# A hybrid encoder layer with product-key experts: the first tile's coefficient matrix built among the query and pick steps, one of its one-hot matrices by ScalarE

### What does this kernel compute?

```python
def _peer(h, peer_wq, peer_keys, peer_u, peer_v):
    ...
        qh = (xb @ peer_wq).reshape(PEER_TOKEN_BLOCK, PEER_HEADS, 2, PEER_HALF)
        s = jnp.einsum('thcd,ckd->thck', qh, peer_keys)
        sv, si = lax.top_k(s, PEER_TOPK)
        cand = sv[:, :, 0, :, None] + sv[:, :, 1, None, :]
        cidx = si[:, :, 0, :, None] * N_KEYS + si[:, :, 1, None, :]
        ...
        top_s, pos = lax.top_k(cand, PEER_TOPK)
        eidx = jnp.take_along_axis(cidx, pos, axis=-1)
        g = jax.nn.softmax(top_s, axis=-1)
        u = jnp.take(peer_u, eidx, axis=0)
        act = jax.nn.gelu(jnp.einsum('thkd,td->thk', u, xb), approximate=False)
        coef = (g * act)
        vv = jnp.take(peer_v, eidx, axis=0)
        return jnp.einsum('thk,thkd->td', coef, vv)

def _layer(x, ...):
    h = _rmsnorm(x, norm1_g)
    proj = h @ w_in                              # q, k, v, a, gate
    ...                                          # stick-breaking attention; GLU, 31-tap conv, LayerNorm, silu
    x = x + jnp.concatenate([att, c], axis=-1) @ w_out
    x = x + _peer(_rmsnorm(x, norm2_g), peer_wq, peer_keys, peer_u, peer_v)
```

### Which lines change?

The 32 quads of the first tile (e = 0) leave the build and are laid among the 46 steps of the second pass that are a query, a pick step or a pick, 32/46 of a quad after each. They use coefficients, one-hot slots and turned picks of their own places in the arena, whose other tensors are put in another order so that what lies there is dead by then. For these quads ScalarE makes X by two functions, relu(1 - |iota - key|), and scales all of Y; VectorE makes only Y's comparison. Before its first work for them ScalarE waits for the stores of the second pass. The second tile is built after the last pick step as before, with a group of dots after every four quads instead of eight.

```diff
-BUILD_SHARE = (8, 16)
+BUILD_SHARE = (4, 16)
...
+    begin = out.index(("fence", "out", 1))
+    assert out.index(("coef", 0)) < begin
+    places = [i for i, it in enumerate(out) if i > begin and it[0] in ("query", "pickstep", "pick")]
+    built, mixed = 0, []
+    for i, it in enumerate(out):
+        mixed.append(it)
+        if i == begin:
+            mixed += [("split", 0), ("turnpicks", 0)]
+        if i in places:
+            upto = QUADS * (places.index(i) + 1) // len(places)
+            mixed += [("quad", 0, q) for q in range(built, upto)]
+            if built < QUADS == upto:
+                mixed.append(("quadend",))
+            built = upto
+    assert built == QUADS
+    out = mixed
...
-        for e in DENSE[G]:
+        for e in DENSE[G][1 - G:]:
...
-    for e in DENSE[0]:
-        out += [("split", e), ("turnpicks", e)]
+    out += [("split", 1), ("turnpicks", 1)]
...
+        cache_all = trunk_sb([P, 16, 512])
...
-        xy = [t.rearrange("p (w t k) -> p w t k", w=2, t=4) for t in (dense_sb(8 * P), dense_sb(8 * P), h_rows[:, 1, :])]
+        def one_hots(part):
+
+            return part.rearrange("p (w t k) -> p w t k", w=2, t=4)
+
+        late_xy = [one_hots(t) for t in (dense_sb(8 * P), dense_sb(8 * P), h_rows[:, 1, :])]
         y_last = dense_sb(D)
-        picksT = dense_sb(2 * 3 * P).rearrange("p (s w t) -> p s w t", s=2, w=3)
+        late_picks = dense_sb(2 * 3 * P).rearrange("p (s w t) -> p s w t", s=2, w=3)
+        o3 = P * NKEY
+        early_picks = dense_sb(3 * P).rearrange("p (w t) -> p w t", w=3)
+        early_xy = [one_hots(t) for t in (dense_sb(8 * P), dense_sb(8 * P), mflat[:, 0:8 * P])]
+        assert o3 <= 16 * 512 + 2 * NT * 512 + 4 * 8 * 46 + 1024 + 4 * 542 + 1024
+
+        def picks_of(e):
+
+            return late_picks[:, e % 2, :, :] if e else early_picks
+
+        def one_hot_slot(it):
+
+            return (late_xy if it[1] else early_xy)[quads.index(it) % XQ]
...
+                    if it[1] == 0:
+                        act.wait_ge(v_out, 16 * (DEC_B + NT - 1))
+                        wait_pass_stored(act, 1)
+                    nc.scalar.copy(picks_of(it[1]).rearrange("p w t -> p (w t)"),
                                    build_bank(it)[:, 0:3 * P]).then_inc(build_ev, 1)
+                    if it[1] == 0:
+                        act.wait_ge(build_ev, n)
+                        then(nc.scalar.mul(picks_of(0)[:, 1, :], picks_of(0)[:, 1, :], -1.0))
...
+                if e == 0:
+                    if m >= XQ:
+                        act.wait_ge(build_mm, built(quads[m - XQ]))
+                    x = one_hot_slot(it)[:, 0, :, :]
+                    for t in range(4):
+                        ins = nc.scalar.activation(x[:, t, :], iota_f[:, :], ACT.Abs,
+                                                   bias=picks_of(0)[:, 1, 4 * q + t:4 * q + t + 1])
+                    then(ins)
+                    then(nc.scalar.activation(x, x, ACT.Relu, scale=-1.0, bias=1.0))
                 act.wait_ge(xy_made, m + 1)
-                for t in range(BY_ACT):
-                    y = xy[m % XQ][:, 1, t, :]
-                    ins = nc.scalar.mul(y, y, picksT[:, e % 2, 2, 4 * q + t:4 * q + t + 1])
+                for t in range(BY_ACT if e else 4):
+                    y = one_hot_slot(it)[:, 1, t, :]
+                    ins = nc.scalar.mul(y, y, picks_of(e)[:, 2, 4 * q + t:4 * q + t + 1])
                 ins.then_inc(y_scaled, 1)
...
-                x, y = xy[m % XQ][:, 0, :, :], xy[m % XQ][:, 1, :, :]
-                first, second, c = (picksT[:, e % 2, w, t0:t0 + 4] for w in range(3))
-                v.tensor_tensor(x, second.unsqueeze(2).to_broadcast([P, 4, P]),
-                                iota_f[:, :].unsqueeze(1).to_broadcast([P, 4, P]), ALU.is_equal)
-                for t in range(BY_ACT, 4):
+                x, y = one_hot_slot(it)[:, 0, :, :], one_hot_slot(it)[:, 1, :, :]
+                first, second, c = (picks_of(e)[:, w, t0:t0 + 4] for w in range(3))
+                if e:
+                    v.tensor_tensor(x, second.unsqueeze(2).to_broadcast([P, 4, P]),
+                                    iota_f[:, :].unsqueeze(1).to_broadcast([P, 4, P]), ALU.is_equal)
+                by_act = BY_ACT if e else 4
+                for t in range(by_act, 4):
                     v.tensor_scalar(y[:, t, :], iota_f[:, :], first[:, t:t + 1], c[:, t:t + 1],
                                     ALU.is_equal, ALU.mult)
-                v.tensor_tensor(y[:, 0:BY_ACT, :], first[:, 0:BY_ACT].unsqueeze(2).to_broadcast([P, BY_ACT, P]),
-                                iota_f[:, :].unsqueeze(1).to_broadcast([P, BY_ACT, P]),
+                v.tensor_tensor(y[:, 0:by_act, :], first[:, 0:by_act].unsqueeze(2).to_broadcast([P, by_act, P]),
+                                iota_f[:, :].unsqueeze(1).to_broadcast([P, by_act, P]),
                                 ALU.is_equal).then_inc(xy_made, 1)
```

More of the change, by code:

```diff
@@ L287, in trunk_sb @@
             return part.rearrange("p (a b c) -> p a b c", a=shape[1], b=shape[2])
+        cache_all = trunk_sb([P, 16, 512])
         kT = trunk_sb([P, CC, NT * P])
         v_sb = trunk_sb([P, NT, AW])
[L291 to L298, removed]
         convS = trunk_sb([P, CC, DEC_B * (HIST + DEC_T)]).rearrange("p c (b w) -> p c b w", b=DEC_B)
         kc_more = trunk_sb([P, 2, 512])
+        convP = trunk_sb([P, CC, HIST + SEQ])
+        g2_bc = trunk_sb([P, D])
+        mixT_all = trunk_sb([P, DC * TMAX])
+        hT_all = trunk_sb([P, DC * TMAX])
+        q_or_top = trunk_sb([P, CC * TMAX])
+        wbuf = trunk_sb([P, 2, DC, 512])
+        work = trunk_sb([P, 4096])
         ident = sb("ident", [P, P])
@@ L379, in trunk @@
         lnr = work[:, CC * TMAX:CC * TMAX + TMAX]
-        qh = mflat[:, 0:2 * TMAX].rearrange("p (a t) -> p a t", a=2)
-        rest = mflat[:, 2 * TMAX:2 * TMAX + 3 * P].rearrange("p (a t) -> p a t", a=3)
+        qh = mflat[:, 8 * P + 7 * P:8 * P + 7 * P + 2 * TMAX].rearrange("p (a t) -> p a t", a=2)
+        rest = mflat[:, 8 * P + 7 * P + 2 * TMAX:DC * TMAX].rearrange("p (a t) -> p a t", a=3)
         x_third = kT[:, :, :].rearrange("p c t -> p (c t)")[:, 0:D]
@@ L1150, in quad @@
                 for t in range(4):
-                    ins = pe.matmul(b[:, t * P:(t + 1) * P], xy[m % XQ][:, 0, t, :], xy[m % XQ][:, 1, t, :],
+                    ins = pe.matmul(b[:, t * P:(t + 1) * P], one_hot_slot(it)[:, 0, t, :], one_hot_slot(it)[:, 1, t, :],
                                     start=(t == 0), stop=True, skip_group_check=True)
@@ L1435, in build_copy @@
                 if it[0] == "turnpicks":
-                    nc.scalar.copy(picksT[:, it[1] % 2, :, :].rearrange("p w t -> p (w t)"),
+                    if it[1] == 0:
+                        act.wait_ge(v_out, 16 * (DEC_B + NT - 1))
+                        wait_pass_stored(act, 1)
+                    nc.scalar.copy(picks_of(it[1]).rearrange("p w t -> p (w t)"),
                                    build_bank(it)[:, 0:3 * P]).then_inc(build_ev, 1)
+                    if it[1] == 0:
+                        act.wait_ge(build_ev, n)
+                        then(nc.scalar.mul(picks_of(0)[:, 1, :], picks_of(0)[:, 1, :], -1.0))
                     return
```

### What did one profiled run look like?

How to read it: one execution, slowest core, us unless ns; L and a number is a source line. 1 busy time by engine, 2 the same in 40 slices (tenths; PEclk the granted TensorE clock), 3 DMA queues, 4 the chain that set the end, 5 groups by cost and what they waited for, 6 DMA issues and landing times.

```text
span 2333.9 us, 18378 instructions
## 1 busy us (share of the span) xinstructions
PE 1801.5 (77%) x5999; PEld 1243.6 (53%) x5999; DVE 1608.5 (69%) x3483; ACT 375.3 (16%) x878; POOL 905.6 (39%) x787
## 2 busy tenths in 40 slices
PE   5969809978878689310066799999996599999999
PEld 2445704456666245210066566666665566666666
DVE  0562895967676559999999755565658976666664
ACT  1231002122213110000066200000007620000000
POOL 0000014644453535553533545454441354454442
PEclk9958958957767789655578899999998799999999
DMA  4503237996775687664733899999993479999998
GB/s 152 162 0 132 103 137 238 330 304 208 231 257 175 207 307 254 197 196 136 235 109 108 310 409 409 409 409 409 409 407 130 144 275 409 409 409 409 409 409 337
DMA packets 229799, 623.81 MB, mean 267 GB/s; under 512 B 62591, under 2 KB 71059, under 8 KB 229696
## 3 DMA queue, kind: packets, MB, share of 16 engines
q0 software_dynamic: 110592, 402.70, 47.0%
q1 hardware_dynamic: 118248, 216.79, 25.4%
q10 hardware_dynamic: 864, 3.15, 0.3%
HBM read 611.75 MB, written 11.04 MB: 267 GB/s over the span
## 4 chain that ended last, share of the span: by engine, by line
PE 44%; DVE 19%; ACT 2%; DMA 1%; issue 1%; POOL 0%; ACTq 0%; SPq 0%; PEldq 0%; DVEq 0%
PE ps L1165 38%; DVE rows L1777 7%; PE ps L1151 3%; PE ps L1094 1%; DVE arena L1807 1%; DVE arena L1812 1%; PE ps L1114 1%; ACT arena L1454 1%; DVE arena L1825 1%; DVE arena L1717 1%; DVE arena L1713 1%; DVE arena L1692 1%; DVE arena L1699 1%; DVE h_rows L1807 1%; DVE arena L1693 1%
## 5 line engine op out<-in xcount | busy, mean ns | idle before, releaser
L860 POOL DMA_INDIRECT rows<-in_peer_u_dram,idx x640 | 774.9, 1211 | 1272.0 <-DVE dots L1777 830.4
L1777 DVE CUSTOM_DVE_ANT_0 rows<-rows,h_rows 128x1024 f32<-128x1024 f32 x640 | 763.9, 1224 | 265.3 <-DMA rows<-in_peer_u_dram,idx 260.8
L1165 PE MATMUL ps<-arena 128*128 128x512 f32 x2048 | 883.0, 594 | 9.6 <-DMA arena<-in_peer_v_dram 6.9
L1165 PEld LDWEIGHTS ps<-arena 128*128 128x128 f32 x2048 | 604.8, 295 | 286.1 <-issue 11.0
L1825 DVE SCALAR_TENSOR_TENSOR arena<-rows,dots,arena 128x1024 f32<-128x1024 f32 x128 | 164.4, 1285 | 86.6 <-DMA rows<-in_peer_v_dram,idx 86.1
L924 PE MATMUL ps<-arena 128*128 128x512 f32 x400 | 177.7, 603 | 1.4 <-DVE arena L1567 1.4
L860 POOL DMA_INDIRECT rows<-in_peer_v_dram,idx x128 | 126.6, 989 | 126.3 <-DVE arena L1825 107.3
L1151 PE MATMUL ps<-arena 128*128 128x128 f32 x688 | 114.7, 322 | 62.2 <-ACT arena L1454 62.2
L1114 PE MATMUL ps<-arena 128*128 128x256 f32 (+1 forms) x512 | 156.5, 464 | 2.3 <-ACT arena L1393 2.3
L1151 PEld LDWEIGHTS ps<-arena 128*128 128x128 f32 x688 | 101.8, 228 | 74.2 <-issue 74.2
L1633 DVE SCALAR_TENSOR_TENSOR arena<-arena 128x128 f32<-128x128 f32 (+1 forms) x360 | 129.4, 435 | 0.8
(11 more groups left out here) (179 smaller groups left out, 1512.5 us busy)
## 6 DMA issues: line engine op xcount, KB each, us to landing
arena<-in_peer_v_dram SPq DMA_DIRECT2D x256, 512.0 KB, 6.8
arena<-in_w_in_dram SPq DMA_DIRECT2D x10, 2048.0 KB, 9.2
arena<-in_peer_wq_dram SPq DMA_DIRECT2D x8, 2048.0 KB, 10.2
rows<-in_peer_u_dram,idx POOLq DMA_INDIRECT x640, 9.1
arena<-in_w_out_dram SPq DMA_DIRECT2D x4, 2048.0 KB, 9.3
arena<-in_cache_k_dram SPq DMA_DIRECT2D x64, 128.0 KB, 7.3
arena<-in_cache_v_dram SPq DMA_DIRECT2D x32, 256.0 KB, 4.3
arena<-in_x_prompt_dram SPq DMA_DIRECT2D x8, 512.0 KB, 9.1
```

What stands on the lines that cost most here:

```text
L860: nc.gpsimd.indirect_dma_start(rows[:, (row + k) % SLOTS, :], None, table[0], bass.IndirectOffsetOnAxis(ap=idx[:, n * GRP + k:n * GRP + k ...
L1165: ins = pe.matmul(bank(2 * s + half), coefs[:, s, :, i], vring[:, n % VRING, 512 * half:512 * (half + 1)], start=(i == 0), stop=False, ski ...
L1777: v.tensor_tensor_reduce(rows[:, r % SLOTS, :], rows[:, r % SLOTS, :], h_rows[:, e % 2, :], 1.0, 0.0, ALU.mult, ALU.add, dots[:, n * GRP + ...
```

### How fast was the old version?

| what | value |
|---|---|
| time, median of 3 | 2330.2 us (2327.92 to 2332.88) |
| the profiled execution: time, span | 2335.86 us, 2333.9 us |
| busy: PE, DVE, ACT, POOL | 1801.5, 1608.5, 375.3, 905.6 us |
| chain that ended last: PE L1165, DVE L1777 | 38%, 7% of the span |
| dots, L1777: instructions, mean | 640, 1224 ns |
| Y of a quad's last token, L1810, mean | 343 ns |
| DVE busy in each 25 us from 950 to 1025 us (queries and picks) | 24.38, 24.73, 24.38 us |
| granted TensorE clock in the same slices | 0.77, 0.64, 0.64 |
| DVE busy in each 25 us from 1200 to 1275 us (build of the first pair) | 22.64, 22.87, 22.63 us |
| ACT busy from 1000 to 1025 us, and from 1225 to 1250 us | 0.00, 17.82 us |

### What was predicted before the run?

VectorE was taken to bound both places, the second pass's queries and the build. From 2330 us, 28 us saved and 88 us of new waits gave 2390 us, range 2335 to 2435 us.

### What happened to the run time?

Slower: a run takes 2.4% more time than it did.

| | before | after |
|---|---|---|
| time, median | 2329.1 us (2326.5 to 2332.9) | 2384.8 us (2383.9 to 2387.6) |
| ratio, 95% interval | | 1.024 (1.0222 to 1.0258) |
| profiled span | 2333.9 us | 2382.6 us |
| busy: PE, DVE, ACT | 1801.5, 1608.5, 375.3 us | 1824.0, 1583.8, 444.9 us |
| last tile's picks ready to be split (build of the rest begins) | 1163.7 us | 1262.8 us |

What follows compares the result with a forecast made beforehand.

Steps and rivals of the forecast that it cites:

- main reason: TensorE's order, second pass: a quad after a query delays the next query and its scores; about 90 us of new waits.
- The saving: Build and second pass, VectorE: 50 us less in the build, 22 us more in query and pick steps; net 28 us.
- the 50 us: Build, VectorE: thirty-two quads leave it, each about 1.55 us from 0.69, 0.55 and 0.34 us less a little overlap.
- The 22 us: Query and pick steps, VectorE: the remaining 128x512 comparison, about 0.68 us, done 32 times.
- The latency: VectorE's quad to its next scores: scalings 1.5, quad's matmuls 1.7, query 6.3, scores 1.6 us; with hand-overs 12 us.
- The 9.4 us named for a query at half clock: Query on TensorE between quad and next scores: 6.3 us at that stretch's clock, up to 9.4 us at half clock.
- The waits: VectorE, twelve queries with a quad just before: 7 to 8 us each after expert dots fill 3 to 6 us.
- ScalarE's wait for the stores: Start of ScalarE's work for the moved quads: some extra waiting, no size given.
- The other side: Expert dots and pick steps cover most of TensorE's turn at high clock; 28 us saved, about 2303 us; faster: chance 0.17.

### Why was the prediction right?

The forecast was 2390 us, within 2335 to 2435, slower with a chance of 0.8; 2384.8 us were measured against 2329.1 us before. It was right in direction and size, and for its main reason. Several of its terms were off, and in the sum they nearly cancelled.

**Main cause.** The change puts a quad's matmuls into TensorE's stream between one query and the next, and those matmuls need what VectorE and ScalarE make in that very step. TensorE therefore can't run the next query and the scores behind it ahead, and VectorE, which sets the pace there, waits for those scores. VectorE's waits for scores grew from 6.8 to 94.9 us. With only TensorE's stream put into another order (the next query and the scores behind it, then the quad) they fell to 13.3 us and the time fell from 2384.8 to 2298.3 us. With the quads behind the last query they were 7.1 us, and the time 2307.4 us. ScalarE's functions are not the cause: with X made by VectorE again, in the places of the change, the waits were 88.4 us and the time 2400.8 us. The Trainium skill says the same of the engine in "TensorE: Matmul & The Clock Gate", step-by-step section: only the weight loads are pulled ahead, and the matmuls "themselves stay in program order". The trace agrees: TensorE idled 6.2 us ahead of a quad while the matmuls of the query behind it had no operand to wait for.

**The saving, forecast as 28 us.** Thirty-two quads at 1.55 us were to leave the build, 50 us, and 22 us of comparisons to come into the pass. The build, counted to the stream's first matmul, became 51.4 us shorter, but not at the price that was named. In the build of the kernel before, a quad takes 1.34 us from start to start:

```profile
1166.36 0.69 DVE L1807 TENSOR_TENSOR arena<-arena,iota_f 128x512 f32<-128x512 f32 x1 [0.95 <-ACT arena L1436]
1166.97 0.34 DVE L1810 TENSOR_SCALAR arena<-iota_f,arena 128x128 f32<-128x128 f32 x1
1167.23 0.55 DVE L1812 TENSOR_TENSOR arena<-arena,iota_f 128x384 f32<-128x384 f32 x1
1167.70 0.69 DVE L1807 TENSOR_TENSOR arena<-arena,iota_f 128x512 f32<-128x512 f32 x1
```

That is 43 us for thirty-two. The rest of the 51.4 us is idle time of VectorE in the build, 13.0 us before and 6.6 us after, and small work that left with the tile, such as the splitting of its picks. The forecast had no term for these, so that the 50 us came out is luck. The 22 us were too many. Y's comparison lasts 0.67 us but the next instruction starts 0.58 us after it, so 32 cost about 19 us. The net of 51.4 and 19 us is 33 us, and the kernel with TensorE's order mended measured 32.4 us less than the kernel before. Both prices were taken from recorded durations, which overlap; start-to-start times were the ones to use. The Trainium skill's "VectorE: DVE Perf Modes", in its section on two instructions with no wait between them, has a model of when an instruction must wait for the earlier ones to finish; an instruction that isn't held starts earlier. The trace agrees for these: in the rows above each one starts about 0.08 us before the recorded end of the one before it.

**The latency, forecast as 12 us.** From VectorE's comparison to its next scores the trace shows 11.3 us: 0.76 us to the scaling, 1.43 us to the quad's matmuls, 1.83 us to the query, 6.40 us to the scores, 0.87 us to the choice. The parts missed a little to both sides. The quad's matmuls had been put at 1.7 us, where the forecast's own row gave 1.4 us (34.5 us for 25 quads); 1.83 us passed before the query began. The scores had been put at 1.6 us and took 0.83 us: TensorE had worked without a break for 8 us by then, and its granted clock was 1.00 from 948.00 us on. The 9.4 us named for a query at half clock was not met, as no query ran at that clock throughout; the twelve behind a quad took 6.0 to 7.5 us. And the query's 6.4 us of the 11.3 are order alone, as the scores behind a query belong to the unit before it; the forecast called them the query's own.

**The waits, forecast as twelve of 7 to 8 us, in all 88 us on top of those there were.** The total grew by exactly that, 94.9 less 6.8 us, but not only from those twelve. These add up to 77 us, 6.4 us each. The rest comes from the first scores of the pass (9.7 instead of 5.0 us), from the last (4.9 us; a quad stands before them, though no query does) and from two units with no quad just before them (1.8 us each). So part of the agreement is luck. That the first wait grew has nothing to do with TensorE's order. VectorE takes a group of dots ahead of a step only where the group stands right behind it, and now a quad stands between the second query and its group. So VectorE has one group of dots to do ahead of its first scores instead of two (4.6 us less), and arrives that much earlier to wait. With the quads behind the last query it had two groups again and waited 5.3 us there. The extra cost of ScalarE's wait for the stores had been named without a size. That wait is in the trace (5.0 us, ended at 854.38 us by a store), but ScalarE then still waited 3.6 us for the first query's product, so nothing shows that it cost time.

The longest wait shows a case that the forecast had not counted. This quad stands right behind the pick step that also gives ScalarE an exponential:

```profile
1118.30 0.68 DVE L1861 TENSOR_TENSOR arena<-arena,iota_f 128x512 f32<-128x512 f32 x1
1118.42 0.26 ACT L1440 ACTIVATE arena<-arena 128x64 f32<-128x64 f32 x1 [9.35 <-DVE arena L1789]
1118.58 1.26 ACT L1494 ACTIVATE arena<-iota_f,arena 128x128 f32<-128x128 f32 x4
1119.87 0.63 ACT L1497 ACTIVATE arena<-arena 128x512 f32<-128x512 f32 x1
1120.53 1.28 ACT L1501 ACTIVATE arena<-arena 128x128 f32<-128x128 f32 x4
...
1121.95 2.05 PE L1183 MATMUL ps<-arena 128*128 128x128 f32 x8 [11.16 <-ACT arena L1501]
...
1130.54 0.69 DVE L1736 MAX8 arena<-ps 128x8 f32<-128x128 f32 x3 [11.55 <-PE ps L1156]
```

ScalarE works in order too. It had stood waiting for the exponential's input (L1440), so X (L1494, L1497) was made after Y's comparison instead of long before it, and the scaling started 2.2 us after the comparison instead of 0.76 us. With no dots between, VectorE waited 11.55 us. In the first six quads, by contrast, X was ready and ScalarE waited 3.1 us for Y's comparison.

**The other side, 2303 us if the dots and pick steps covered TensorE's turn.** They didn't, but the same sum, the saving with no new waits, describes the kernel with TensorE's order mended: 2298.3 us.

### What carries over to other kernels?

Before work is laid into "free" time of an engine, read that engine's stream in program order: an instruction that needs this step's result must stand behind all that the pacing engine will need next, or it takes away the engine's lead. Here the same instructions in another order on one engine turned 2384.8 us into 2298.3 us. The sum for such a change has two terms, the work moved and the latency from the new dependence to the next result less what fills it; take both from start-to-start times in a timeline, not from mean durations.

### What did the runs show of the hardware?

The same eight matmuls of a quad took nearly twice as long at the lower granted clock. In the kernel with the mended order, two neighbouring quads:

```profile
868.44 1.13 PE L1183 MATMUL ps<-arena 128*128 128x128 f32 x8 [0.36 <-ACT arena L1513]
```

```profile
868.40:869.40 1.00, 0.96 (x8) 0.99 (x9) 1.00 (x3) 1.00 (x4) 1.00 (x1) 1.00 0.00 0
877.50:879.50 2.00, 1.93 (x9) 1.96 (x10) 2.00 (x5) 0.77 (x2) 1.70 (x2) 0.51 0.84 309
```

The first, 0.36 us after other work, ran at a granted clock of 1.00, which is 2.4 GHz. The second, 2.17 us after, took 2.05 us at 0.51, next to the lower level of 1.2 GHz. The idle time just before does not decide the clock alone. This quad of the same kernel followed 3.26 us of idle time and still took 1.13 us, with a granted clock of 1.00 from 937.30 to 938.30 us:

```profile
937.26 1.13 PE L1183 MATMUL ps<-arena 128*128 128x128 f32 x8 [3.26 <-ACT arena L1513]
```

In the changed kernel the quads among the first queries followed about 6.2 us of idle time and took 2.04 us, and a query right behind a quad took 6.0 to 7.5 us, against 5.33 us at the full clock; so a lost lead also costs some clock. For the twelve quads with a query behind them that comes to about 26 us, an estimate: 12 times 0.9 us for the quads, and 79 us instead of 64 us for their queries. How much of the 86.5 us that TensorE's order is worth goes by way of the clock was not separated.
